# Memory values of a hybrid decoder layer: four groups of 512 columns, and a cross-attention tail in another order

### What does this kernel compute?

```python
# D_MODEL = 1024, N_MEM = 256, X_HEADS = 4, X_HEAD_DIM = 256, all float32
merged = jnp.concatenate([a_out, b_out], axis=-1) * head_norm_g
h = h + merged @ w_out                              # end of the mixer
...
def cross_attention(hn, mem_n, w_cq, w_ckv, w_co):
    q = (hn @ w_cq).reshape(b, s, X_HEADS, X_HEAD_DIM)
    kv = (mem_n @ w_ckv).reshape(b, m, 2, X_HEADS, X_HEAD_DIM)
    k, v = kv[:, :, 0], kv[:, :, 1]                 # v: the memory values
    scores = jnp.einsum('bshd,bmhd->bhsm', q, k) / math.sqrt(X_HEAD_DIM)
    p = jax.nn.softmax(scores, axis=-1)
    o = jnp.einsum('bhsm,bmhd->bshd', p, v).reshape(b, s, D_MODEL)
    return o @ w_co
...
h = h + (relu(hn @ w_ff1) ** 2) @ w_ff2             # hidden size 4096
```

### Which lines change?

A memory-value group now covers 512 columns, two heads, of one block of 128 tokens: four groups in place of eight, each over the same 8 blocks of the contracted dimension, with one ScalarE and one VectorE instruction each for its two parts. Their counts, their PSUM banks and their places in the three engines' lists are changed to match. In the tail of the cross-attention, the third head's product with the values moves into the middle of the first unit of the output product, the fourth head's to behind that unit, and the turns (transposes) of the third and fourth heads' outputs move on by half a unit and a unit.

```diff
-MEM_BANK = (3, 3, 3, 3, 4, 6, 7, 6) + (3, 2, 3, 2, 3, 6, 3, 3)
+MEM_BANK = (3, 3, 3, 3, 4, 6, 7, 6) + (3, 3, 3, 3)
...
# ScalarE (VectorE likewise, with split_lo)
             def mem_values_hi(i):
-                h, mb = divmod(i, MB)
+                c, mb = divmod(i, MB)
                 act.wait_ge(kv2_done, KC + i + 1)
-                split_hi(V2[:, 0, mb, tok(h, QUART)], PS[:, MEM_BANK[KC + i], quarts[0]], RSM[:, mb:mb + 1]).then_inc(kv2_hi, 1)
+                split_hi(V2[:, 0, mb, halves[c]], PS[:, MEM_BANK[KC + i], :], RSM[:, mb:mb + 1]).then_inc(kv2_hi, 1)
 
             weights_hi(act, U_OUT_B)
+            merged_hi(2)
             mem_values_hi(0)
-            merged_hi(2)
             weight_hi(act, U_OUT_B + 1, 0)
-            mem_values_hi(1)
             weight_hi(act, U_OUT_B + 1, 1)
...
             weights_hi(act, U_CQ)
-            mem_values_hi(2)
             rows_hi(r1, 1, H1_T, G_CROSS)
...
-            mem_values_hi(3)
+            mem_values_hi(1)
             weights_hi(act, U_CQ + 2, U_CQ + 3)
...
-            mem_values_hi(4)
             probs_hi(0)
             weights_hi(act, U_CO)
-            mem_values_hi(5)
+            mem_values_hi(2)
             probs_hi(1)
             exponentials(2)
             exponentials(3)
-            mem_values_hi(6)
             cross_out(0)
             cross_out(1)
             probs_hi(2)
             cross_out_hi(0)
             weights_hi(act, U_CO + 1)
-            mem_values_hi(7)
+            mem_values_hi(3)
             probs_hi(3)
+            cross_out_hi(1)
+            weight_hi(act, U_CO + 2, 0)
             cross_out(2)
-            cross_out_hi(1)
-            weights_hi(act, U_CO + 2)
+            weight_hi(act, U_CO + 2, 1)
             cross_out(3)
             cross_out_hi(2)
             weights_hi(act, U_CO + 3)
...
# TensorE
             def mem_values(i, ks=range(KC)):
-                h, mb = divmod(i, MB)
+                c, mb = divmod(i, MB)
...
-                    u = U_V2[2 * (h // 2) + k // 4]
+                    u = U_V2[2 * c + k // 4]
                     wait_unit(u, k % 4)
-                    cols = quarts[h % 2]
-                    last = three(PS[:, MEM_BANK[KC + i], quarts[0]], MEM_HI[:, k, tok(mb)], MEM_LO[:, k, tok(mb)],
-                                 W_HI[PLACE[u]][:, k % 4, cols], W_LO[PLACE[u]][:, k % 4, cols], k == 0, k == KC - 1)
+                    last = three(PS[:, MEM_BANK[KC + i], :], MEM_HI[:, k, tok(mb)], MEM_LO[:, k, tok(mb)],
+                                 W_HI[PLACE[u]][:, k % 4, :], W_LO[PLACE[u]][:, k % 4, :], k == 0, k == KC - 1)
...
             mem_values(0, lo_half)
-            mem_values(1, lo_half)
-            mem_values(0, hi_half)
+            mem_values(0, (4, 5))
             pe.wait_ge(o_scaled, 2)
             turn(lambda k: O[:, tok(k)], 0, (2, 3), (2, 3)).then_inc(mt_turned, 1)
-            mem_values(1, hi_half)
+            mem_values(0, (6, 7))
             rows_product(merged, merged_ready, 4, U_OUT_B, hi_half).then_inc(r1.done, 1)
             rows_product(merged, merged_ready, 5, U_OUT_B + 1, hi_half, lambda: turn_rows(r1, 0)).then_inc(r1.done, 1)
-            mem_values(2)
+            mem_values(1, lo_half)
             turn_rows(r1, 1)
-            mem_values(3)
+            mem_values(1, hi_half)
...
-                pe.wait_ge(kv2_lo, KC + (MB * h + MB if h else 6))
+                pe.wait_ge(kv2_lo, KC + (2 if h < 2 else 4))
...
             scores(1)
-            mem_values(4, lo_half)
+            mem_values(2, (0, 1))
             turn_q2(1)
-            mem_values(4, hi_half)
+            mem_values(2, (2, 3))
             turn_probs(0)
-            mem_values(5)
+            mem_values(2, hi_half)
             turn_probs(1)
             scores(2)
             scores(3)
-            mem_values(6)
+            mem_values(3, lo_half)
             cross_attend(0)
             cross_attend(1)
             turn_probs(2)
             turn_cross(0)
-            mem_values(7)
+            mem_values(3, hi_half)
             turn_probs(3)
-            cross_attend(2)
             turn_cross(1)
...
-            rows_product(rows_of(O2_T), out_ready, 4, U_CO, lo_half, lambda: cross_attend(3)).then_inc(w_used, 1)
-            turn_cross(2)
-            rows_product(rows_of(O2_T), out_ready, 5, U_CO + 1, lo_half, lambda: turn_cross(3)).then_inc(w_used, 1)
+            rows_product(rows_of(O2_T), out_ready, 4, U_CO, lo_half, lambda: cross_attend(2)).then_inc(w_used, 1)
+            cross_attend(3)
+            rows_product(rows_of(O2_T), out_ready, 5, U_CO + 1, lo_half, lambda: turn_cross(2)).then_inc(w_used, 1)
+            turn_cross(3)
             rows_product(rows_of(O2_T), out_ready, 4, U_CO + 2, hi_half).then_inc(r2.done, 1)
```

More of the change, by code:

```diff
@@ L405, in freed @@
                 U_OUT_B: (r1.done, 1), U_OUT_B + 1: (r1.done, 2), U_CQ + 2: (q2_done, 1), U_CQ + 3: (q2_done, 2),
-                U_V2[1]: (kv2_done, KC + 4), U_V2[3]: (kv2_done, 2 * KC), U_CO + 2: (r2.done, 1), U_CO + 3: (r2.done, 2)}[u]
+                U_V2[1]: (kv2_done, KC + 2), U_V2[3]: (kv2_done, KC + 4), U_CO + 2: (r2.done, 1), U_CO + 3: (r2.done, 2)}[u]
     def place_free(eng, u):
@@ L449, in load_unit @@
                     elif u == U_FF + 3:
-                        sp.wait_ge(kv2_done, 2 * KC)
+                        sp.wait_ge(kv2_done, KC + 4)
                     elif u == U_FF + 4:
@@ L1041, in mem_values_lo @@
             def mem_values_lo(i):
-                h, mb = divmod(i, MB)
+                c, mb = divmod(i, MB)
                 dve.wait_ge(kv2_hi, KC + i + 1)
-                split_lo(V2[:, 1, mb, tok(h, QUART)], PS[:, MEM_BANK[KC + i], quarts[0]], V2[:, 0, mb, tok(h, QUART)], RSM[:, mb:mb + 1]).then_inc(kv2_lo, 1)
+                split_lo(V2[:, 1, mb, halves[c]], PS[:, MEM_BANK[KC + i], :], V2[:, 0, mb, halves[c]], RSM[:, mb:mb + 1]).then_inc(kv2_lo, 1)
             for h in range(HEADS):
@@ L1095, in _ @@
             weights_lo(dve, U_OUT_B)
+            merged_lo(2)
             mem_values_lo(0)
-            merged_lo(2)
             weight_lo(dve, U_OUT_B + 1, 0)
-            mem_values_lo(1)
             weight_lo(dve, U_OUT_B + 1, 1)
@@ L1117, in _ @@
             weight_lo(dve, U_CQ, 1)
-            mem_values_lo(2)
             rows_lo(r1, 1, H1_T, G_CROSS)
             weights_lo(dve, U_CQ + 1)
-            mem_values_lo(3)
+            mem_values_lo(1)
             weights_lo(dve, U_CQ + 2, U_CQ + 3)
@@ L1159, in _ @@
             inverse(1)
-            mem_values_lo(4)
             probs_lo(0)
             weights_lo(dve, U_CO)
-            mem_values_lo(5)
+            mem_values_lo(2)
             probs_lo(1)
@@ L1168, in _ @@
             inverse(3)
-            mem_values_lo(6)
             probs_lo(2)
@@ L1172, in _ @@
             weights_lo(dve, U_CO + 1)
-            mem_values_lo(7)
+            mem_values_lo(3)
             probs_lo(3)
@@ L1469, in mem_values @@
                         pe.wait_ge(mt_lo, 2)
[L1470 to L1473, removed]
                     else:
@@ L1476, in mem_values @@
                 for k in ks:
-                    u = U_V2[2 * (h // 2) + k // 4]
+                    u = U_V2[2 * c + k // 4]
                     wait_unit(u, k % 4)
-                    cols = quarts[h % 2]
-                    last = three(PS[:, MEM_BANK[KC + i], quarts[0]], MEM_HI[:, k, tok(mb)], MEM_LO[:, k, tok(mb)],
-                                 W_HI[PLACE[u]][:, k % 4, cols], W_LO[PLACE[u]][:, k % 4, cols], k == 0, k == KC - 1)
-                    if i % 4 == 3 and k == 3:
+                    last = three(PS[:, MEM_BANK[KC + i], :], MEM_HI[:, k, tok(mb)], MEM_LO[:, k, tok(mb)],
+                                 W_HI[PLACE[u]][:, k % 4, :], W_LO[PLACE[u]][:, k % 4, :], k == 0, k == KC - 1)
+                    if mb == 1 and k == 3:
                         last.then_inc(w_used, 1)
@@ L1531, in turn_probs @@
                 else:
-                    pe.wait_ge(kv2_lo, KC + 4)
+                    pe.wait_ge(o_done, 2)
                 turn(lambda mb: E[:, h, tok(mb)], 2, range(MB), range(MB)).then_inc(pt_turned, 1)
```

### Where does the old version spend its time?

The page is one execution under the profiler, slowest core; times in us unless marked ns, Lnnn a source line. Parts: engine busy times, 40 slices in busy tenths (PEclk is TensorE's granted clock), DMA queues, the critical chain, the costliest instruction groups (busy, mean ns, idle before and its releaser), DMA issues.

```text
span 336.3 us, 4616 instructions; the slowest of 8 cores (333.7 to 336.3 us)
## 1 busy us (share of the span) xinstructions
PE 325.6 (97%) x1786; PEld 280.5 (83%) x1786; DVE 259.9 (77%) x304; ACT 236.1 (70%) x335; POOL 34.9 (10%) x39
## 2 busy tenths in 40 slices
PE   6999999999999999999999999999999999999992
PEld 6888888888888889999989988997778888887882
DVE  1774406997666997999888798879869997868794
ACT  3677744866768948585745697687889967768762
POOL 1000020000000532454110010000230000000000
PEclk9999999999999999999999999999999999999998
DMA  7999918205659360490659979977999999999931
GB/s 180 317 305 346 333 31 240 95 33 196 180 191 282 100 242 0 158 272 17 244 198 295 259 257 281 316 262 261 256 310 283 319 340 337 334 339 333 340 122 63
DMA packets 12549, 77.91 MB, mean 232 GB/s; under 512 B 1520, under 2 KB 1648, under 8 KB 4208
## 3 DMA queue, kind: packets, MB, share of 16 engines
q1 hardware_dynamic: 12240, 77.40, 71.7%
q10 hardware_dynamic: 288, 0.22, 0.2%
HBM read 77.09 MB, written 0.52 MB: 231 GB/s over the span
## 4 chain that ended last, share of the span: by engine, by line
PE 75%; DVE 12%; DMA 6%; ACT 3%; POOL 1%; issue 1%; POOLq 0%; ACTq 0%
PE ps L1229 20%; PE ps L1231 20%; PE ps L1230 20%; DMA w_raw<-weights 5%; DVE w_lo L386 4%; PE ps L1235 4%; DVE one_minus_beta L988 3%; PE ps L1365 3%; PE ps L1269 3%; PE ps L1272 2%; PE ps L1275 2%; DVE memT_lo L344 2%; DMA gains_and_bias<-small 1%; ACT w_hi L338 1%; POOL row_stats L540 1%
## 5 line engine op out<-in xcount | busy, mean ns | idle before, releaser
L386 DVE TENSOR_TENSOR w_lo<-w_raw,w_hi 128x1024 fp32r<-128x1024 f32 (+1 forms) x78 | 114.0, 1495 | 26.9 <-ACT w_hi L338 26.9
L338 ACT ACTIVATE w_hi<-w_raw 128x1024 fp32r<-128x1024 f32 (+1 forms) x78 | 94.6, 1257 | 17.0 <-DMA w_raw<-weights 16.9
L1229 PE MATMUL ps<-w_hi,h_T 128*128 128x512 f32 x80 | 32.1, 402 | 0.0
L1229 PE MATMUL ps<-w_hi,xT_hi 128*128 128x512 f32 x80 | 31.5, 394 | 0.0
L1231 PE MATMUL ps<-w_hi,h_T 128*128 128x512 f32 x80 | 31.3, 391 | 0.0
L1231 PE MATMUL ps<-w_hi,xT_lo 128*128 128x512 f32 x80 | 31.2, 390 | 0.0
L1230 PE MATMUL ps<-w_lo,h_T 128*128 128x512 f32 x80 | 31.2, 390 | 0.0
L1230 PE MATMUL ps<-w_lo,xT_hi 128*128 128x512 f32 x80 | 31.2, 390 | 0.0
L1229 PE MATMUL ps<-w_hi,ff_hidden_T 128*128 128x512 f32 (+1 forms) x68 | 25.8, 379 | 0.3 <-DVE w_lo L386 0.3
L1231 PE MATMUL ps<-w_hi,ff_hidden_T 128*128 128x512 f32 (+1 forms) x68 | 25.6, 377 | 0.0
L1230 PE MATMUL ps<-w_lo,ff_hidden_T 128*128 128x512 f32 (+1 forms) x68 | 25.6, 377 | 0.0
(11 more groups left out here) (221 smaller groups left out, 761.8 us busy)
## 6 DMA issues: line engine op xcount, KB each, us to landing
w_raw<-weights SPq DMA_DIRECT2D x47, 1024.0 KB, 8.9
w_ahead<-weights SPq DMA_DIRECT2D x10, 1024.0 KB, 9.6
x_rows<-x_rows SPq DMA_DIRECT2D x4, 1024.0 KB, 20.1
x_and_key_weights<-first SPq DMA_DIRECT2D x7, 512.0 KB, 10.6
x_later<-x_later SPq DMA_DIRECT2D x4, 512.0 KB, 16.3
w_raw_A<-weights SPq DMA_DIRECT2D x1, 1024.0 KB, 5.0
w_raw_B<-weights SPq DMA_DIRECT2D x1, 1024.0 KB, 9.9
memT<-mem_t SPq DMA_DIRECT2D x1, 1024.0 KB, 10.4
```

The lines of the kernel that those rows point to most:

```text
L338: return nc.scalar.activation(out, src, ACT.Copy)
L386: dve.tensor_tensor(piece(W_LO, u, j), raw_piece(u, j), f32(piece(W_HI, u, j)), ALU.subtract).then_inc(w_lo, 1)
L1229: mm(out, s_hi, m_hi, start=first, stop=False)
```

### How fast was the old version?

| what | value |
|---|---|
| median of 3 runs | 337.81 us (337.33 to 338.92) |
| the profiled execution, its own time | 338.26 us |
| its span, slowest core | 336.3 us |
| TensorE (PE) busy | 325.6 us, 97% |
| VectorE (DVE) busy | 259.9 us, 77% |
| ScalarE (ACT) busy | 236.1 us, 70% |
| chain that ended last: PE, DVE, DMA | 75%, 12%, 6% |
| DMA traffic | 77.91 MB, mean 232 GB/s |

### What was expected?

TensorE was taken to set the time, hardly idling between 170 and 240 us. The terms -1.2 + 0.7 + 0.3 + 1.4 = +1.2 us took 337.8 to 339.0 us; predicted 338.8 us, range 336.5 to 340.3.

### What happened to the run time?

Change in run time: +0.55%.

The changed kernel takes 339.65 us in the median of eight runs (before, with as many: 337.99). The ratio is 1.0055, with a 95% interval of 1.0043 to 1.0066: slower by 1.7 us by the medians and by 1.9 us by the ratio, which leaves out one slow run of the eight on each side (354.98 and 357.31 us). On the page, the span went from 336.3 to 337.5 us, TensorE does 96 matmuls fewer, and the two engines that split the data do no more work than before.

The account below looks back on a forecast made before the run.

Parts of the forecast that it names:

- the same: Whole kernel: the outcome that its time is neither faster nor slower, chance 0.62, against 0.11 faster and 0.27 slower.
- The saving on TensorE: Memory values: 96 wide matmuls (21.8 us) in place of 192 narrow ones (23.0 us), a gain of 1.2 us.
- The wait for the weight piece behind the first group's copy: Mixer's output product: second weight unit split only after the first value group's copy; with the row sum's wait, about 0.7 us.
- The wait of the third head's product for the last group: Third head's product: last value group's low part queues behind a weight unit on VectorE, about 0.3 us.
- The wait at the fourth head: Product needing the fourth head: third head's turn 1.4 us later, about 3.15 us of TensorE work left, wait about 1.4 us.
- Carried into the feed-forward part: After the cross-attention: the summed loss of 1.2 us carries into the feed-forward part, where TensorE is full until 320 us.

### Why was the prediction right in its direction, and where its sum was short?

The forecast was 338.8 us, slower by about 1 us from four terms: a gain of 1.2 us on TensorE, and three waits behind ScalarE and VectorE. The kernel came out at 339.65 against 337.99 us, ratio 1.0055 (1.0043 to 1.0066). The time lies in the forecast range. The most chance, 0.62, had been given to "the same", and the interval lies clear of 1, by about half a per cent.

**Main cause.** The third head's output is turned (transposed) on TensorE 1.9 us later than before, and what follows from that turn through ScalarE and VectorE takes as long as ever. Counted from the first matmul of the first value group, the turn starts at 51.5 us before and at 53.4 us in the changed kernel; from the turn to the second row sum behind the cross-attention both take 11.85 us. These two parts make up the stretch that is 1.9 us longer (63.4 and 65.3 us). The wide matmuls save about 1.1 us ahead of the turn, and four delays there cost about 3 us: a weight piece (half of a weight unit) that is split too late, a PSUM bank that is not yet free, a last value group that is ready too late, and six wide matmuls that now stand in front of the turn. TensorE then waits 1.31 us in the second half of the output product for VectorE's low part of the fourth head. That wait comes from the late turn and not from more work: with the new order alone, on the narrow groups, the same pause of 1.31 us was there, the turn came at 52.9 us and the stretch was 1.39 us longer. Nor is the old order a way out with wide groups: with them in it, the third head's product waited 2.0 us for the last group's copy, the turn came at 53.65 us, and the stretch was 2.1 us longer than before. A group of two heads is ready, split, only when both heads are, and the third head pays for it one way or the other. With one weight piece moved into VectorE's idle time behind the late turn, the 11.85 us became 10.85 and the stretch 1.0 us shorter.

**The saving on TensorE.** It was put at 1.2 us, from matmul starts 0.227 us apart with 512 columns and 0.120 us with 256. The first group shows 0.27 us less (5.69 in place of 5.96), four times that is 1.1 us. Right, about a tenth too large. The Trainium skill's page "TensorE: Matmul & The Clock Gate" (section "Back-to-back issue gap") gives N / 2.4 + 2.5 ns for an isolated matmul at full clock, which is 216 and 109 ns, and about 131 ns for N = 512 in a sustained stream. As an estimate from the first rule the gain would be 192 x 0.109 - 96 x 0.216 = 0.2 us, by this trace's distances it is 1.2 us; the trace lies 11 ns above the isolated rule at both widths, and far above the sustained figure, so the measured distances decide.

**The wait for the weight piece behind the first group's copy.** The forecast was that the second weight unit of the mixer's output product is split too late, 0.7 us with the row sum behind it. TensorE paused 0.50 us for the piece, and the row sum's transposes cost 0.24 us more (0.42 us in place of 0.23 ahead of them, 0.41 in place of 0.36 behind). With the piece split ahead of the first group's copy the stretch became 0.8 us shorter. Right.

**The wait of the third head's product for the last group.** Forecast 0.3 us, measured 0.31. In the changed kernel VectorE had ScalarE's half of that group at 224.33 us and started its own at 224.73, when the weight unit ahead of it in its list was through. The Trainium skill's page "Perfetto Trace Analysis" (section "Tensor Engine Instruction (MATMUL, LD_WEIGHTS)") says that ScalarE, VectorE and GpSimd take their instructions strictly in order. The trace agrees, with these 0.4 us.

**The wait at the fourth head.** Forecast 1.4 us, measured 1.31. Right: before, 4.56 us passed between the third head's turn and the matmul that needs the fourth head's output, and TensorE had work throughout. Now it has 3.2 us of work there (229.85 us to 233.07, where that matmul would have started), and the chain through ScalarE and VectorE takes as long as ever (4.53 us).

**The step that failed: the bank.** The sum has no term for what the diff's first line says: all four groups use one PSUM bank, where the narrow ones mostly alternated. The fourth group therefore waits for VectorE's copy of the third: 0.26 us between two starts, and 0.1 us more on the first matmul behind the pause. VectorE's list has a share in that: ScalarE's half of the third group was done at 214.95 us, and VectorE began its own at 215.16, behind a weight unit. The part of the kernel from the queries' first turn to the output product, with the last two groups in it, went from 20.30 to 19.46 us. Of these 0.84 us, 0.79 are the third head's product, which left that part, so it gained 0.05 us in place of 2 x 0.27 = 0.54, and about 0.5 us were lost there. The rows show about 0.36 us of this as the bank's; the rest was not isolated. So -1.1 + 0.8 + 0.5 + 0.3 + 1.3 = +1.8 us, against 1.9 measured in the stretch and 1.2 in the sum. The forecast of 338.8 us was even below that sum of its own, 339.0.

**"Carried into the feed-forward part."** The forecast took the loss of the stretch to reach the end in full. In the changed kernel nothing came back: behind the stretch, every core took 92.04 to 92.07 us. But before the change three of the eight cores took 92.56 to 94.07 us there, so 0.4 us of the 1.9, in the mean of the cores of the two profiled executions, was made up; the forecast had no term for that.

**What stays open.** Whether all waits taken away together would leave the kernel faster than before was not settled: with both weight pieces moved the ratio was 1.0005 (0.9964 to 1.0045), and a try at the last two waits put a wait of 1 us into another place. An estimate from the two runs with one piece moved each: the turn at 52.65 us as in the one and 10.85 us behind it as in the other make 63.5 us, just above the 63.4 before. The bank's wait was seen in the trace, but no run at full clock took it away.

### What carries over to other kernels?

When an instruction is made twice as wide, its consumers wait for the whole of it: look up, for each half's consumer, what stands ahead of the wider copy in the in-order lists of the other engines. When a step is moved back on the busy engine, list what the others do between that step and its next use and subtract the work that is left to cover it (here 4.56 us of chain against 3.2 us of cover gave the wait within 0.1 us). And count the buffers: a group that uses the same bank as the one ahead of it waits for that one's copy (0.26 us here); that a second bank would have saved this was not shown.

### What did the runs show of the hardware that was not expected?

The feed-forward part behind the stretch is not shorter than 92.03 us on any core of the six kernels that ran at full clock (before, after and four variations), but on some cores it is longer, and this goes with ScalarE's waits for weights from DMA. Between 245 and 330 us ScalarE waited at most 11.2 us for them on 25 of the 48 cores, and there the part took 92.03 to 92.15 us. On 21 cores it waited 11.7 us or more, up to 14.9, and there the part took 92.41 to 94.66 us. The two cores between, with 11.5 us, took 92.04 and 92.24. Of the changed kernel all eight cores are in the first set, of the kernel before five, with a weight piece moved ahead of the third head two. An early end of the stretch does not by itself put a core into the second set: with wide groups in the old order the stretch was the longest, 65.5 us, and five cores were in it. So part of what is gained ahead of such a stream may not reach the end, here up to 2.6 us on a core; what makes one core wait longer than another was not isolated.
